# Projecting the memory keys and values during the prefix normalization instead of after the prefix pass

**Trace summary.** How to read it: one execution, slowest core, us unless ns; L and a number is a source line. 1 busy time by engine, 2 the same in 40 slices (tenths; PEclk the granted TensorE clock), 3 DMA queues, 4 the chain that set the end, 5 groups by cost and what they waited for, 6 DMA issues and landing times.

```text
span 1122.6 us, 14009 instructions; the slowest of 8 cores (1094.6 to 1122.6 us)
## 1 busy us (share of the span) xinstructions
PE 786.2 (70%) x4734; PEld 436.2 (39%) x4734; DVE 366.7 (33%) x672; ACT 275.5 (25%) x550; POOL 127.9 (11%) x146
## 2 busy tenths in 40 slices
PE   0549534947696976764747487899766576999892
PEld 0414332635344544442323254354444333444341
DVE  0715651330243644442222044121101247133223
ACT  2424631320222322233232122002111053021111
POOL 3500340011000021011110200000113200000000
PEclk9998756968697999986868799899979677999997
DMA  5580365219606164760030999534388920133442
GB/s 136 181 169 1 113 152 73 39 76 129 81 0 93 21 126 112 149 121 1 11 52 6 132 166 124 76 57 61 44 120 125 125 35 1 75 113 113 150 150 112
DMA packets 95911, 101.62 MB, mean 91 GB/s; under 512 B 12881, under 2 KB 90722, under 8 KB 90978
## 3 DMA queue, kind: packets, MB, share of 16 engines
q0 software_dynamic: 68560, 48.89, 32.4%
q1 hardware_dynamic: 26642, 51.84, 14.1%
q10 hardware_dynamic: 640, 0.01, 0.0%
HBM read 133.72 MB, written 15.89 MB: 133 GB/s over the span
## 4 chain that ended last, share of the span: by engine, by line
PE 41%; DMA 25%; DVE 12%; ACT 9%; issue 7%; POOL 3%; SPq 2%; DVEq 0%; ACTq 0%; POOLq 0%
PE P L251 23%; DMA wsl<-w_in 11%; PE P L245 8%; DMA xsl<-xp 4%; DMA ckb<-ck 4%; DVE ysl L1185 2%; DMA wsl<-w_mem_kv 2%; DVE ysl L1191 2%; ACT xsl L1188 2%; SPq L100 1%; ACT ob L584 1%; PE P L1182 1%; POOL xsb L283 1%; DVE rinv L1040 1%; POOL st L591 1%
## 5 line engine op out<-in xcount | busy, mean ns | idle before, releaser
L251 PE MATMUL P<-hT,wsl 128*128 128x512 bf16 (+5 forms) x1680 | 311.1, 350 | 37.8 <-DMA wsl<-w_in 28.7
L251 PEld LDWEIGHTS P<-hT,wsl 128*128 128x128 bf16 (+2 forms) x1680 | 160.9, 112 | 183.7 <-issue 74.6
L1182 PE MATMUL P<-wout,branchT 128*128 128x512 bf16 x576 | 126.8, 382 | 7.3 <-DVE ysl L1185 5.7
L245 PE MATMUL P<-wsl,hT 128*128 128x384 bf16 x576 | 101.0, 333 | 18.1 <-DMA wsl<-w_in 14.0
L1182 PEld LDWEIGHTS P<-wout,branchT 128*128 128x128 bf16 x576 | 56.5, 99 | 77.7 <-issue 12.0
L245 PEld LDWEIGHTS P<-wsl,hT 128*128 128x128 bf16 x576 | 56.6, 100 | 54.8 <-issue 22.1
L291 PE MATMUL T<-ident,xsb 128*128 128x128 bf16 x304 | 35.2, 303 | 48.2 <-POOL xsb L283 26.4
L245 PE MATMUL P<-wsl,branchT 128*128 128x384 bf16 x256 | 45.4, 333 | 23.4 <-DMA wsl<-w_in 23.4
L100 POOL DMA_DIRECT2D wsl<-w_in x21 | 24.6, 1173 | 314.1 <-PE P L251 159.2
L251 PE MATMUL P<-branchT,wsl 128*96 128x512 bf16 (+1 forms) x160 | 41.4, 425 | 18.0 <-DMA wsl<-w_in 16.9
L344 DVE TENSOR_TENSOR branchT<-branchT,sg 128x512 bf16<-128x512 bf16 (+1 forms) x48 | 17.1, 358 | 111.3 <-ACT sg L342 111.0
(11 more groups left out here) (145 smaller groups left out, 875.7 us busy)
## 6 DMA issues: line engine op xcount, KB each, us to landing
wsl<-w_in POOLq DMA_DIRECT2D x15, 1536.0 KB, 14.4
xsl<-xp SPq DMA_DIRECT2D x16, 1024.0 KB, 6.8
xsl<-xpre SPq DMA_DIRECT2D x8, 1024.0 KB, 7.8
wout<-w_out POOLq DMA_DIRECT2D x4, 2048.0 KB, 48.1
yp<-ysl SPq DMA_DIRECT2D x8, 1024.0 KB, 4.7
S0f<-s SPq DMA_DIRECT2D x32, 144.0 KB, 2.4
ss<-S0f SPq DMA_DIRECT2D x32, 144.0 KB, 2.1
wsl<-w_mem_kv POOLq DMA_DIRECT2D x4, 1024.0 KB, 11.2
```

The costliest lines, as they stand in the source:

```text
L245: K.op("pe", lambda e, k=k: e.matmul(ps[:, 0:ncols], lhsT=hT[:, k, tok0:tok0 + 128], rhs=wslot[:, k, 0:ncols], start=(k == 0), stop=(k == ...
L251: K.op("pe", lambda e, k=k: e.matmul(ps[0:M, 0:ntok], lhsT=wslot[:, k, c0:c0 + M], rhs=hT[:, k, tok0:tok0 + ntok], start=(k == 0), stop=(k ...
L1182: K.op("pe", lambda e, k=k, q=q, pi=pi: e.matmul(P[pi][:, 0:512], lhsT=branchT[:, k, t * 128:(t + 1) * 128], rhs=wout[:, k, q * 512:(q + 1 ...
```

**Starting point.**

| | us |
|---|---|
| median of 2 runs | 1121.76 (1119.32 to 1124.2) |
| profiled execution, its own time | 1124.33 |
| profiled execution, span of the slowest core (core 3) | 1122.6 |
| spans of the 8 cores | 1094.6 to 1122.6 |
| TensorE matmul busy | 786.2 (70%) |
| VectorE, ScalarE, GpSimd busy | 366.7, 275.5, 127.9 |
| chain that ended last: TensorE, DMA, VectorE, ScalarE | 41%, 25%, 12%, 9% |

**Computes.**

```python
def memory_kv(mem, mem_norm_w, w_mem_kv):
    m = rmsnorm(mem, mem_norm_w) @ w_mem_kv          # (256 x 2048) @ (2048 x 1024)
    mk, mv = jnp.split(m, 2, axis=-1)
    ...

def mixer_layer(x, mk, mv, s0, norm_w, w_in, ...):
    h = rmsnorm(x, norm_w)
    proj = h @ w_in
    ...
    o_b, s_new = gla(q, k, v, log_a, s0)             # recurrent over tokens
    o_x = memory_attention(x_q, mk, mv)
    ...
    y = x + branches @ w_out
```

**Change tried.** The four jobs of the memory projection move to the head of the job list, ahead of the prefix's own four. The separate memory stage behind the prefix pass is gone, with its barriers. In its place the stage that normalizes the prefix now normalizes ten tiles, the two of the memory first; when the second of them is transposed, the memory projection becomes a generator of 12 steps that alternates with the remaining steps of the norm. The values' bf16 copy now reads the staging tile instead of PSUM.

```diff
+        J(wkv_v, 0, 256); J(wkv_v, 256, 256); J(wkv_v, 512, 256); J(wkv_v, 768, 256)
         J(win_v, C_BR, 16); J(win_v, C_BK, 384); J(win_v, C_BV, 384); J(win_v, C_BV + 384, 384)
-        J(wkv_v, 0, 256); J(wkv_v, 256, 256); J(wkv_v, 512, 256); J(wkv_v, 768, 256)
         J(win_v, C_BR, 16); J(win_v, C_BQ, 384); J(win_v, C_BK, 384); ...
...
-                norm_scope([(dr["xpre"], 8, 0)], normw_col, "normw_col", branchT, "hTp")
+                with ExitStack() as ns:
...
+                    ng = norm_gen((xsl, xsb_, jnk),
+                                  [(dr["mem"], 2, 0, hmT, "hmT", memw_col, "memw_col"),
+                                   (dr["xpre"], 8, 0, branchT, "hTp", normw_col, "normw_col")],
+                                  None, None, None, None, prog=nprog)
+                    while 1 not in nprog:
+                        next(ng)
+
+                    def memkv_gen():
+                        si = 0
+                        for j in range(4):
+                            wslot, wk = wget()
+                            wprefetch()
+                            isK = j < 2
+                            jj = j % 2
+                            for t in range(2):
+                                pi = (2 * j + t) % 2
+                                for k in range(16):
+                                    K.op("pe", lambda e, k=k, t=t, pi=pi: e.matmul(P[pi][:, 0:256], lhsT=hmT[:, k, t * 128:(t + 1) * 128],
+                                                                                  rhs=wslot[:, k, 0:256], start=(k == 0), stop=(k == 15)),
+                                         reads=["hmT", wk], writes=[PK[pi]], signal=(k == 15))
...
+                                K.op("act", lambda e, pi=pi, sgi=sgi: e.copy(out=stg[sgi][:], in_=P[pi][:, 0:256]), reads=[PK[pi]],
+                                     writes=[f"stg{sgi}"])
+                                K.dma("sp", dr["mk" if isK else "mv"][t * 128:(t + 1) * 128, jj * 256:(jj + 1) * 256], stg[sgi][:],
+                                      reads=[f"stg{sgi}"])
+                                if not isK:
+                                    K.op("dve", lambda e, pi=pi, t=t, jj=jj: e.tensor_copy(out=Vb[:, t, jj * 256:(jj + 1) * 256],
+                                                                                          in_=stg[sgi][:]),
+                                         reads=[f"stg{sgi}"], writes=["Vb"])
+                                yield
+                            if isK:
+                                for hh in range(2):
+                                    pi = 2 + hh
+                                    proj_feat(hmT, "hmT", 0, 256, wslot, wk, hh * 128, 128, P[pi], PK[pi])
+                                    K.op("dve", ... KT[:, 2 * jj + hh, :] ...)
+                                    yield
+
+                    mg = memkv_gen()
+                    gens = [ng, mg]
+                    while gens:
+                        for g_ in list(gens):
+                            try:
+                                next(g_)
+                            except StopIteration:
+                                gens.remove(g_)
+                    K.barrier()
...
-            with ExitStack() as ms:
-                hmT = sb(ms, "hmT", [128, 16, 256], BF16)
-                stg = [sb(ms, f"stg{i}", [128, 256], F32) for i in range(2)]
-                norm_scope([(dr["mem"], 2, 0)], memw_col, "memw_col", hmT, "hmT")
-                si = 0
-                for j in range(4):
...
-                K.barrier()
```

More of the change, by code:

```diff
@@ L264, in rstd_from_ss, with norm_gen @@
             K.op("dve", lambda e: e.reciprocal(out=stt[:, 6:7], in_=stt[:, 5:6]), reads=[stk], writes=[stk])
-        def norm_gen(stack_bufs, src_list, dstT, dstk, wcol, wcolk):
+        def norm_gen(stack_bufs, src_list, dstT, dstk, wcol, wcolk, prog=None):
             xsl, xsb_, jnk = stack_bufs
             nx, nbf = len(xsl), len(xsb_)
-            tl = [(src, t, col0 + t * 128) for (src, ntiles, col0) in src_list for t in range(ntiles)]
+            tl = []
+            for ent in src_list:
+                src, ntiles, col0 = ent[:3]
+                dT, dk, wc, wck = ent[3:] if len(ent) > 3 else (dstT, dstk, wcol, wcolk)
+                tl += [(src, t, col0 + t * 128, dT, dk, wc, wck) for t in range(ntiles)]
             n = len(tl)
             def load(i):
-                src, t, c0 = tl[i]
+                src, t, c0 = tl[i][:3]
                 K.dma("sp", xsl[i % nx][:], src[t * 128:(t + 1) * 128, :], writes=[f"xsl{i % nx}"])
@@ L295, in back @@
             def back(i):
-                src, t, c0 = tl[i]
+                src, t, c0, dT, dk, wc, wck = tl[i]
                 for tb in range(2):
                     K.op("dve", lambda e, tb=tb: e.tensor_tensor(
-                        out=dstT[:, tb * 8:(tb + 1) * 8, c0:c0 + 128], in0=T[tb][:].rearrange("p (k i) -> p k i", k=8),
-                        in1=wcol[:, tb * 8:(tb + 1) * 8].unsqueeze(2).broadcast_to([128, 8, 128]), op=ALU.mult),
-                         reads=[TK[tb], wcolk], writes=[dstk])
+                        out=dT[:, tb * 8:(tb + 1) * 8, c0:c0 + 128], in0=T[tb][:].rearrange("p (k i) -> p k i", k=8),
+                        in1=wc[:, tb * 8:(tb + 1) * 8].unsqueeze(2).broadcast_to([128, 8, 128]), op=ALU.mult),
+                         reads=[TK[tb], wck], writes=[dk])
+                if prog is not None:
+                    prog.append(i)
             for i in range(min(nx - 1, n)):
@@ L804, in build_program @@
                          reads=[TK[tb]], writes=[dstk])
-                norm_scope([(dr["xpre"], 8, 0)], normw_col, "normw_col", branchT, "hTp")
+                with ExitStack() as ns:
+                    xsl = [sb(ns, f"xsl{i}", [128, D], F32) for i in range(4)]
+                    xsb_ = [sb(ns, f"xsb{i}", [128, D], BF16) for i in range(3)]
+                    jnk = sb(ns, "jnk", [128, D], BF16)
+                    hmT = sb(ns, "hmT", [128, 16, 256], BF16)
+                    stg = [sb(ns, f"stg{i}", [128, 256], F32) for i in range(2)]
+                    nprog = []
+                    ng = norm_gen((xsl, xsb_, jnk),
[17 more added lines that the diff above has]
+                                         reads=["hmT", wk], writes=[PK[pi]], signal=(k == 15))
+                                sgi = si % 2
+                                si += 1
+                                K.op("act", lambda e, pi=pi, sgi=sgi: e.copy(out=stg[sgi][:], in_=P[pi][:, 0:256]), reads=[PK[pi]],
[11 more added lines that the diff above has]
+                                    proj_feat(hmT, "hmT", 0, 256, wslot, wk, hh * 128, 128, P[pi], PK[pi])
+                                    K.op("dve", lambda e, pi=pi, hh=hh, jj=jj: e.tensor_copy(out=KT[:, 2 * jj + hh, :], in_=P[pi][:, 0:256]),
+                                         reads=[PK[pi]], writes=["KT"])
+                                    yield
[8 more added lines that the diff above has]
+                    K.barrier()
@@ L819, in build_program @@
             if stop == 'pregla':
-                K.barrier()
-                return nc
-            with ExitStack() as ms:
-                hmT = sb(ms, "hmT", [128, 16, 256], BF16)
-                stg = [sb(ms, f"stg{i}", [128, 256], F32) for i in range(2)]
-                norm_scope([(dr["mem"], 2, 0)], memw_col, "memw_col", hmT, "hmT")
-                if stop == 'm1':
-                    K.barrier()
-                    return nc
-                si = 0
-                for j in range(4):
[L832 to L864, removed]
@@ L866, in build_program @@
-            if stop == 'memkv':
                 K.barrier()
```

**Effect.** Change in run time: -0.52%.

The changed kernel is faster by half a per cent: ratio 0.9948 to the kernel before, 95% interval 0.993 to 0.9967, or about 6 us where 28 were forecast. (Medians: 1120.96 us of 31 runs against 1125.22 us of 30; they contain some disturbed executions, which the ratio leaves out.) The profiled execution took 1114.14 us, the low end of what the kernel does.

What follows compares the result with a forecast made beforehand. Where the change acts, weight transfers and the latency of short chains were taken to bound the kernel, not TensorE. Keys 30 us later minus 58 us removed gave -28, about 1094 us, range 1080 to 1107.

Steps and rivals of the forecast that it cites:

- memory stage removed: Behind the prefix pass: the stage from its load at 234.2 us to 292.4 lies wholly on the path; its 58 us go.
- prefix norm stage ends later: Ahead of the prefix pass: with the memory slices and their projection the stage ends near 98 us instead of 54, 44 later.
- start of the prefix pass gives back: Prefix pass: gate slice fetched during the fourth memory slice, so keys start about 14 us in instead of 27, near 112.
- only the key slice is requested at the start: Start of the prefix pass: with the gate slice already fetched, only this request remains; keys can start about 14 us in.
- worst case: Stage before the prefix pass: each of four memory slices takes 27 us, keys start near 145, time 1130 us; slower 0.03.

**Why the prediction was too optimistic.**

The change gained half a per cent because most of what it removed came back in front of the prefix pass: the removed memory stage was worth 53.4 us, and the first keys of the prefix pass were evicted 47.0 us later (means of the 8 cores). The forecast had 30 for these 47, and two causes of about equal size make up the difference. The first is the form in which the projection was put beside the norm: it saved no time. With the alternation alone undone, projection after norm in the same place, the stage that normalizes the prefix ended at 94.8 us instead of 105.1, the first keys came 10.0 us earlier, and the kernel took 0.9831 of the time before. The second is the key slice of the next pass (a slice is the columns of weights that one job brings), which shared the DMA with three loads: with these put behind it, the first keys came 8.1 us earlier and the kernel took 0.9832.

The direction, the place and the sum's form (a stage removed, a longer stage in front, a part given back by an earlier gate slice) were right. Each of the three terms was off the same way:

| term | forecast | measured, mean of 8 cores |
|---|---|---|
| memory stage removed | -58 | -53.4 |
| prefix norm stage ends later | +44 | +52.3 |
| start of the prefix pass gives back | -14 | -5.3 |
| sum | -28 | -6.4 |

- **The longer stage** failed as a step, in its overlap. The prediction let the slices set the pace (with two slots, the third can be asked for only when the first is consumed), with the norm filling the gaps, and put the end near 98 us. That end was met only without the alternation. With it, each engine takes its queue in order, so a norm tile's square waits behind the copy of a product, and the next product behind that tile's transposes: 6 to 8 us a tile on core 5 even where no slice is waited for, against 4 us for the norm alone. From the first product on, the stage took 61.6 us side by side; one after the other, the same norm tiles took 26 and the projection 34.2 us. The rest of the 10.3 us is the wait for the first slice: TensorE stood for it for 8.8 us, and the norm stood still too (from 36 to 46 us on core 5), though its loads were in, because its next square was behind the copy. The slice itself was not late: it landed between 40 and 47 us on the eight cores, and the forecast had allowed 50 to 52.

  Two runs bear on other explanations, the transfers and the late request. With the last two slices not transferred at all (the values left out) the stage ended only 2.6 us earlier, at 102.5, so neither their round trip through the slots nor their bytes set it. With the first two requested at the head of the program it ended at 106.6, no earlier: the wait for them went, but their bytes pushed the constants and token loads back by 12 us. What the alternation would take with the first slice there in time and the loads undisturbed was not run.

  A part of the longer stage can also be TensorE's granted clock, a mix of its two levels (2.4 and 1.2 GHz): from the first product to the end of the stage it was 0.81 in the changed kernel and 0.92 with the alternation undone, and the projection's products kept TensorE 28.7 instead of 24.9 us. How much of the stage this makes is not shown.

  The Trainium skill's page "Perfetto Trace Analysis" says under "Optimization Strategy" that stretches with different busiest engines may be improved by interleaving them; the run with the alternation undone shows the opposite for this form of it, by 10.3 us.

- **The start of the prefix pass** failed in its "only the key slice is requested at the start". That holds for the weights; the norm of the main tokens requests 3 MB at the same moment. On core 5 the slice took 21.2 us, and TensorE stood 8.9 us for it after the products of the gates. With these loads put behind it, it took 13.7 us there, and the first key product came 14.0 us after the opening of the pass instead of 21.7 (means of 8 cores), just as forecast. The trace before had the loads beside the gate and key slices too, where 27 us passed until the keys; the forecast used that number for the kernel before and not for the changed one. Its worst case calls these 27 us the time of the key slice; the slice itself took 23.0 us there and landed 2 us before the keys started, which stood behind the gates.

- **The removed stage** was mis-sized by being read from one core. On the slowest core it took 58 us, from its load at 234.2 to 292.4. Read the same way, core 7 took 59 us and the other six 50 to 53, 53.5 on the mean. From the first request of a slice in that stage to its end, cores 3 and 7 took 41 us and the other six 34 to 36. That reading needs no run, but why those two cores were slower was not looked into.

With both causes taken away in one kernel, the main pass opened at 260.3 us, 22.9 earlier than before the change, and the ratio was 0.9796, which is 23 us too. So the forecast's 28 us, less the 5 of the mis-sized stage, were to be had by moving this work, but not with the alternation and the loads as they were. The ratios of the single undoings have intervals of 0.9 and 1.5 per cent and say little on how the two share this; the stages say it better. At the first keys they gain 10.0 and 8.1 us alone and 17.8 together, at the opening of the main pass 8.2 and 9.6 alone and 16.5 together. Nothing is added or lost behind: the mean span of the eight cores in the profiled executions was 1110.0 us before, 1103.4 changed, 1096.4 without the alternation, 1095.6 with the loads behind the slice, and 1086.6 with both.

**What to carry to other kernels.**

Two chains merged step by step into the same in-order queues can take as long as one after the other, and longer where both stand still for a transfer that only one of them needs: before counting on overlap, follow one turn through every engine's queue and ask what each instruction stands behind. A transfer on the critical chain may be covered by a chain of nearly equal length beside it, and then taking it away gives little: look at how long the engine itself waited for it. When a stage moves, look at what else asks for the DMA at its new place, and take the size of a removed stage from all cores, not only from the slowest.

**What the runs showed of the hardware.**

One key slice (1.5 MB in SBUF, converted on the way from 3 MB) took 13.7 us on core 5 from request to landing when it had the DMA to itself, and 21.2 us with three 1 MB loads issued beside it on another engine's queue, from 0.3 us before it to 0.6 us after it (12.5 and 20.6 us on the mean of 8 cores). Two memory slices asked for at the head of the program held back the constants' small transfers: the first instruction that needs them started at 29.2 us instead of 17.6 (means of 8 cores). The Trainium skill's page "DMA: Bandwidth & Descriptors" says under "Issuing engines are not separate DMA queues" that transfers started by different engines run on the same 16 DMA engines and interleave; both pairs of numbers agree.
